# Two first blocks on one load of the mixer weights, FFN weights put back in thirds, conversions tied to banks

## The chip, the cores and the metric

The kernel runs on all 8 cores of one Trainium2 chip. Each core works on its own part of the sequences and no core talks to another. The metric is the device time of the slowest core in microseconds (us). The cores of one die are 0 to 3, of the other 4 to 7.

## What is computed

A bidirectional encoder of two layers over 1024 channels, applied with shared weights to two batches. Each layer is:

```
h = rmsnorm(x, g_pre_mix)
u = h @ w_in                    # [pool P | conv B | conv C | conv V | gate_a | gate_b], 6 x 1024 columns
y_a = pool_scale * concat_g( (centred_mean_w(u_pool_g) - u_pool_g) @ pool_w[g] ),  w in 2, 4, 8, 16
y_b = B * dwconv3_centred(C * V)
m = sigmoid(gate_a) * y_a + sigmoid(gate_b) * y_b
x = x + rmsnorm(m @ w_out, g_post_mix)
f = rmsnorm(x, g_pre_ffn)
hid = silu(f @ w_ffn_gate) * (f @ w_ffn_up)          # 2816 hidden channels
x = x + rmsnorm(hid @ w_ffn_down, g_post_ffn)
```

Inputs and outputs are f32; the matrix products are made in bf16 with f32 sums.

## The kernel before

Each core has three sequences of 2048 positions (u = 0, 1, 2). Channels lie on the 128 partitions, positions on the free axis. A sequence is cut into blocks of 512 positions; in layer 0 the third one is cut into five blocks of 414 (the last 408), since it needs a halo. `_phases()` lists them: 13 blocks of layer 0, then 12 of layer 1, numbered p = 0 to 24.

A block goes through four stages. `mixer(p)` runs over eight column groups c of 128 channels; `front(c)` projects V, C and the pooled part (the pool matrix is folded into the projection, see below) and does the pooling and the convolution on VectorE (DVE), and `gates(c)` projects the two gates and B and makes column c of m. In the code `gates(c - 1)` follows `front(c)`. `w_out(p)` projects m back; `gate_up(p)` runs over 22 units j of the hidden channels; `down(p)` projects them back over eight columns. The norms between are lists of small steps (`prep_steps`, `chain_mix`, `chain_ffn`), put into `back` by `defer` and run one by one from `tick`, which every projection calls: one step for every 8 matmuls, after a first delay in matmuls. `drain_tag` runs what is left. The blocks are interleaved: mixer(p), gate_up(p - 1), w_out(p), down(p - 1), so block 0 and block 1 each run their own mixer.

Every engine has its own instruction stream in the order in which the Python code emits it (`Sched`); waits are worked out from the buffers read and written. SP's stream issues plain loads and stores, GpSimd's (POOL) the casting ones and some additions, ScalarE's (ACT) the loads and stores of x.

Weights come in units through one ring of 19712 bf16 columns per partition (`RING`, 5.05 MB). A first pass of the code records the order of the units (`rec`), the second one issues each as soon as there is room (`try_issue`, called from `pump` in `load_unit` and `release`). Units are "vc" (V and C, 2048 columns), "gb" (both gates and B, 3072), "od" (w_out, 1024), "gu" (gate and up, 2048), "dd" (down, 2816), "cs" (folded pool projection, 1024), "pt" and "pw" (for the folding). In layer 0 the first use of a unit casts it from the f32 input into the ring on GpSimd's queue; the same call then stores it as bf16 to DRAM on SP's queue (`half`, tiles hvc, hgb, hod, hgu, hdd), and all later uses read that copy. `precompute(l, g)` folds the pool matrix of group g into the pooled projection; in layer 0 the result stays in `stage` (the memory of of_t) for block 0 and goes to `wcs` for the others. All four groups are done ahead of block 0's `prep_steps`.

For layer 1 the bf16 copies are made ahead by 54 DMAs from DRAM to DRAM on GpSimd's queue (`convert`), in the order vc, gb, od, gu, dd: six in each gate_up(p - 1) of p = 2 to 10, at j = 2, 5, 8, 11, 14, 17. They wait for nothing but GpSimd's stream.

Of the kernel before, what the change touches and what calls it, by code (L numbers as in the profile page):

```python
# [9 lines left out]
ALU = mybir.AluOpType  # L10
# [122 lines left out]
def build_nc():  # L133
# [21 lines left out]
    with contextlib.ExitStack() as es:  # L155
# [33 lines left out]
        def emit_all(S, plan, rec):  # L189
# [6 lines left out]
            HID = [Buf() for _ in range(JC)]  # L196
            TB_ = [Buf() for _ in range(10)]
# [12 lines left out]
            st = {"bank": 0, "sg": 0, "sq": 0}  # L210
# [71 lines left out]
            def load_unit(kind, l, i, nel, off=0):  # L282
                u = ringst["unit"]
                ringst["unit"] = u + 1
                if plan is None:
                    rec.append((kind, l, i, off, nel))
# [152 lines left out]
            def load_x(p):  # L439
# [9 lines left out]
                if p == 0:  # L449
                    edge_x(0)  # L450
                    for k in range(0, KC, 2):
                        S.dma("sp", (lambda q, k=k: q.dma_start(out=xt[:, k:k + 2, lo:hi],
                                                                in_=src[:, k:k + 2, d0 + lo:d0 + hi])),
                              ("x0", k), writes=xb[k:k + 2])
                    return
# [13 lines left out]
            def prep_steps(p, eng):  # L469
# [17 lines left out]
                def hk(k):  # L487
                    r = cell["r"]
                    stt(hm_t[:, k, 0:HW], xt[:, k, 0:HW], cc(gb + k), rst[r][:, 0:HW], ALU.mult, ALU.mult,
                        reads=(xb[k], RSB[r], CSB), writes=(H[k],))  # L490
                    if k == KC - 1:
                        free["rs"].append(r)
# [31 lines left out]
            def convert(l, key):  # L524

                for k, i in key:
                    nb = Buf()
                    S.dma("pool", (lambda g, k=k, i=i: g.dma_start(out=half[k][l, i], in_=full[k][0][l, i])),
                          ("cv", st.setdefault("cv", 0) % 8), writes=(nb,) + ((CVB[st["cv"] % 8],)))
                    st["cv"] += 1  # L530
                    WB[(k, l, i)] = nb
# [13 lines left out]
            def mixer(p):  # L545
# [7 lines left out]
                def front(c):  # L553
                    par = c % 2
                    g = c // 2
                    wdw = WIN[g]
                    un = load_unit("vc", l, c, 2048)
                    cv, yb, up, y = T_CV[par], T_YB[par], T_UP[par], T_Y[par]
                    b = proj(un, 0, hm_t, H, c0, CW // n, n)
                    act(sv(T(cv, c0, c0 + CW), n), pv(b, n, CW // n), AF.Copy, reads=BB(b, n), writes=(TB_[cv],))  # L560
                    b = proj(un, 1024, hm_t, H, c0, CW // n, n)
                    tt(sv(T(cv, c0, c0 + CW), n), pv(b, n, CW // n), sv(T(cv, c0, c0 + CW), n), ALU.mult,
                       reads=BB(b, n) + [TB_[cv]], writes=(TB_[cv],))
                    release(un)
                    if p == 0:
                        b = proj(None, c, hm_t, H, 0, HW // n, n)
                    else:
                        un = load_unit("cs", l, g, 1024, (c % 2) * 1024)
                        b = proj(un, 0, hm_t, H, 0, HW // n, n)
                    act(sv(T(up, 0, HW), n), pv(b, n, HW // n), AF.Copy, reads=BB(b, n) + [MISC], writes=(TB_[up],),  # L570
                        scale=psw[:, l * KC + c: l * KC + c + 1])
                    if p > 0:
# [31 lines left out]
                def gates(c):  # L604
                    par = c % 2
                    yb, y = T_YB[par], T_Y[par]
                    un = load_unit("gb", l, c, 3072)
                    ga = sigmoid(proj(un, 0, hm_t, H, o0, OW), OW)
                    tt(sgt[ga][:, 0:OW], sgt[ga][:, 0:OW], T(y, o0, o1), ALU.mult, reads=(SGB[ga], TB_[y]),
                       writes=(SGB[ga],), eng="pool")  # L610
                    gb_ = sigmoid(proj(un, 1024, hm_t, H, o0, OW), OW)
                    b = proj(un, 2048, hm_t, H, o0, OW)
                    release(un)
# [4 lines left out]
                    tt(m_t[:, c, 0:OW], sgt[ga][:, 0:OW], sgt[gb_][:, 0:OW], ALU.add,  # L618
                       reads=(SGB[ga], SGB[gb_]), writes=(M[c],))

                for c in range(KC):
                    if p == 0 and c == 4:
                        load_x(1)
                    front(c)
                    if c > 0:
                        gates(c - 1)
                gates(KC - 1)
# [90 lines left out]
            def w_out(p):  # L718
                l, OW = PH[p][0], PH[p][5]
                sm = new_sum()  # L720
                for c in range(KC):
                    un = load_unit("od", l, c, 1024)
                    b = proj(un, 0, m_t, M, 0, OW)
# [4 lines left out]
            def gate_up(p, conv):  # L728

                l, OW = PH[p][0], PH[p][5]  # L730
                drain_tag(("m", p))
                for j in range(JC):
                    if j % 3 == 2 and j // 3 < len(conv):
                        convert(1, conv[j // 3:j // 3 + 1])
                    un = load_unit("gu", l, j, 2048)
# [6 lines left out]
                    tt(hid[:, j, 0:OW], pv(bu, 1, OW), tmp, ALU.mult, reads=BB(bu) + [SGB[gi]], writes=(HID[j],))  # L742

            def down(p):
# [3 lines left out]
                for c in range(KC):  # L748
                    un = load_unit("dd", l, c, 2816)
# [6 lines left out]


            load_x(0)
            scales()
            for g in range(4):  # L760
                precompute(0, g)
            for f in prep_steps(0, "dve"):
                if f is not None:
                    f()
            todo = [(k, i) for k in ("vc", "gb", "od", "gu", "dd") for i in range(full[k][1])]
            for p in range(NPH):
                drain_tag(("p", p))
                mixer(p)
                if p + 1 < NPH:
                    defer(0, prep_steps(p + 1, "pool"), ("p", p + 1))  # L770
                if p > 0:
                    gate_up(p - 1, todo[(p - 2) * 6:(p - 1) * 6] if p >= 2 else [])
                w_out(p)
                if 2 <= p < 6:
                    precompute(1, p - 2)
                if p > 0:
                    down(p - 1)
            gate_up(NPH - 1, [])
# [152 lines left out]
```

How the kernel before makes its waits and increments, by code:

```python
        def run_stream(engine, name):  # L795
            for waits, fn, ikey, iamt in S.streams[name]:
                for key, val in waits:
                    engine.wait_ge(sems[key], val)
                if fn is not None:
                    ins = fn(engine)
                    ins.then_inc(sems[ikey], iamt)
```

## Time and profile before

| | us |
|---|---|
| three runs | 5359.32, 5524.47, 5781.13 (median 5524.47) |
| the profiled execution | 5369.17 |
| its span (slowest core, core 0) | 5367.6 |
| spans of its eight cores | 5334.1 to 5367.6 |
| PE busy | 5167.5 |
| DVE, ACT, POOL busy | 2994.5, 2914.8, 1349.8 |

All rows below are of core 0 in the profiled execution, and times in them are counted from the start of its span. Busy time of PE is modelled from matmuls that overlap, so what counts is where it is idle. PEclk is the granted clock of TensorE as a share of full speed. The DMA share is the mean busy share of the core's 16 DMA engines and can pass 1 where packets overlap.

### The profile page before, as it was taken

How to read it: one execution, taken by the hardware profiler on the slowest of the kernel's cores; microseconds unless marked ns; L12 is line 12 of the kernel's file. 1: busy time of each engine (PE TensorE's matmuls, PEld its weight loads, DVE VectorE, ACT ScalarE, POOL GpSimd, SP SyncE). 2: the span in 40 equal slices, each digit the busy share in tenths (PEclk: the TensorE clock that was granted, in tenths of full speed). 3: DMA queues.
4: the chain of work that ended last, by engine and by line, in shares of the span. 5: the costliest groups of instructions: out<-in, count | busy, mean ns of one | idle time of the engine just before them, and what ended most of it. 6: DMA issues, size and time to landing. Idle time of an engine off the chain costs nothing.

```text
span 5367.6 us, 90199 instructions; the slowest of 8 cores (5334.1 to 5367.6 us)
## 1 busy us (share of the span) xinstructions
PE 5167.5 (96%) x28488; PEld 2793.3 (52%) x28488; DVE 2994.5 (56%) x4099; ACT 2914.8 (54%) x4883; POOL 1349.8 (25%) x1153
## 2 busy tenths in 40 slices
PE   6689999999999998899999999999999999999998
PEld 4435455454554554455566455455554554555543
DVE  3546474564654754665576475474664754755633
ACT  3455554555555655555565565555655655556543
POOL 1223322133232222132213222132132131321321
PEclk8899999999999999999999999999999999999999
DMA  9698787766866868976677466465565664665654
GB/s 201 181 204 244 177 196 214 186 203 180 213 191 176 218 215 204 235 225 203 203 209 206 149 203 197 151 198 170 182 195 156 197 193 153 199 183 171 178 157 126
DMA packets 336143, 1025.25 MB, mean 191 GB/s; under 512 B 31584, under 2 KB 62432, under 8 KB 334560
## 3 DMA queue, kind: packets, MB, share of 16 engines
q1 hardware_dynamic: 244448, 804.01, 47.4%
q0 software_dynamic: 40272, 115.42, 14.2%
q10 hardware_dynamic: 50960, 100.04, 6.8%
q8 instruction: 242, 3.96, 0.3%
q14 instruction: 221, 1.81, 0.1%
HBM read 949.49 MB, written 164.76 MB: 208 GB/s over the span
## 4 chain that ended last, share of the span: by engine, by line
PE 86%; DMA 7%; DVE 3%; issue 1%; ACT 1%; POOL 1%; DVEq 0%; POOLq 0%; ACTq 0%; SPq 0%
PE ps L359 86%; DMA ring<-hgu 4%; DMA hvc<-ring 1%; DVE tm L374 1%; DMA ring<-wgu 1%; DVE hf_t L377 1%; DVE sg L374 1%; DMA ring<-hod 1%; DVE tm L377 1%; DMA ring<-pwd 0%; DMA hgu<-ring 0%; DVE of_t L377 0%; ACT sg L371 0%; DMA ring<-wvc 0%; POOL ac L374 0%
## 5 line engine op out<-in xcount | busy, mean ns | idle before, releaser
L359 PE MATMUL ps<-hm_t,ring 128*128 128x258 bf16 (+7 forms) x13312 | 2028.7, 315 | 34.0 <-DVE tm L374 16.7
L359 PE MATMUL ps<-hf_t,ring 128*128 128x512 bf16 (+2 forms) x8800 | 1846.6, 372 | 57.0 <-DMA ring<-hgu 45.7
L359 PEld LDWEIGHTS ps<-hm_t,ring 128*128 128x128 bf16 x13312 | 1303.8, 98 | 747.8 <-issue 43.1
L359 PEld LDWEIGHTS ps<-hf_t,ring 128*128 128x128 bf16 x8800 | 862.5, 98 | 1029.7 <-issue 76.3
L374 DVE TENSOR_TENSOR sg<-ps,sg 128x512 f32<-128x512 f32 (+2 forms) x750 | 501.4, 668 | 943.1 <-ACT sg L371 928.4
L374 POOL TENSOR_TENSOR ac<-ac,sq 128x512 f32<-128x512 f32 (+5 forms) x444 | 519.9, 1172 | 1920.6 <-ACT sq L371 1903.0
L359 PE MATMUL ps<-hid,ring 128*128 128x512 bf16 (+2 forms) x4400 | 921.3, 371 | 0.0
L371 ACT ACTIVATE sg<-ps 128x512 f32<-128x512 f32 (+2 forms) x950 | 544.2, 573 | 627.5 <-PE ps L359 609.5
L371 ACT ACTIVATE sg<-sg,onef 128x512 f32<-128x512 f32 (+2 forms) x950 | 670.1, 705 | 89.5 <-ACT sg L371 2.2
L359 PEld LDWEIGHTS ps<-hid,ring 128*128 128x128 bf16 x4400 | 430.5, 98 | 481.9
L371 ACT ACTIVATE sg<-sg 128x512 f32<-128x512 f32 (+2 forms) x950 | 582.8, 614 | 89.0 <-ACT sg L371 2.6
L374 POOL TENSOR_TENSOR sg<-sg,tm 128x512 f32<-128x512 f32 (+2 forms) x200 | 282.4, 1412 | 1282.0 <-ACT sg L371 744.8
L377 DVE SCALAR_TENSOR_TENSOR om_t<-om_t,cs,rs 128x512 f32<-128x512 f32 (+2 forms) x200 | 235.0, 1206 | 579.1 <-ACT rs L371 579.1
L374 DVE TENSOR_TENSOR tm<-tm 128x512 f32<-128x512 f32 (+7 forms) x500 | 439.5, 879 | 31.6 <-DVE tm L374 0.5
L371 ACT ACTIVATE of_t<-ps 128x512 f32<-128x512 f32 (+3 forms) x216 | 125.7, 582 | 567.2 <-PE ps L359 566.8
L377 DVE SCALAR_TENSOR_TENSOR tm<-tm,cs 128x512 f32<-128x512 f32 (+2 forms) x400 | 293.0, 732 | 222.6 <-ACT tm L371 201.4
L374 DVE TENSOR_TENSOR hid<-ps,sg 128x512 bf16<-128x512 f32 (+2 forms) x550 | 369.1, 671 | 59.6 <-PE ps L359 2.8
L359 PE MATMUL ps<-m_t,ring 128*128 128x512 bf16 (+2 forms) x1600 | 343.1, 376 | 25.1 <-DMA ring<-hod 19.8
L371 ACT ACTIVATE tm<-ps,psw 128x528 f32<-128x528 f32 (+2 forms) x200 | 136.4, 682 | 403.0 <-PE ps L359 402.9
L374 DVE TENSOR_TENSOR ac<-ac,sq 128x512 f32<-128x512 f32 (+3 forms) x156 | 180.6, 1158 | 289.7 <-ACT sq L371 284.4
L374 POOL TENSOR_TENSOR x_t<-x_t,om_t 128x512 f32<-128x512 f32 (+2 forms) x200 | 291.7, 1464 | 59.9 <-DVE om_t L377 59.9
L359 PEld LDWEIGHTS ps<-m_t,ring 128*128 128x128 bf16 x1600 | 157.5, 99 | 207.0 <-issue 35.5
(51 smaller groups left out, 2436.8 us busy)
## 6 DMA issues: line engine op xcount, KB each, us to landing
ring<-hgu SPq DMA_DIRECT2D x476, 512.0 KB, 4.3
ring<-hgb SPq DMA_DIRECT2D x161, 768.0 KB, 7.5
ring<-hdd SPq DMA_DIRECT2D x170, 704.0 KB, 4.2
ring<-hvc SPq DMA_DIRECT2D x169, 512.0 KB, 5.3
ring<-wcs SPq DMA_DIRECT2D x192, 256.0 KB, 5.2
ring<-hod SPq DMA_DIRECT2D x187, 256.0 KB, 3.8
yout<-x_t ACTq DMA_DIRECT2D x12, 2048.0 KB, 16.1
yout<-of_t POOLq DMA_DIRECT2D x48, 512.0 KB, 11.7
```

The lines of the kernel that those rows point to most:

```text
L359: ins = pe.matmul(out_ap, lhsT=pairs[i][0], rhs=pairs[i][1], start=(i == 0), stop=(i == n - 1))
L371: S.op("act", (lambda a: a.activation(out=out, in_=in_, func=func, **kw)), reads=reads, writes=writes)
L374: S.op(eng, (lambda v: v.tensor_tensor(out=out, in0=in0, in1=in1, op=op)), reads=reads, writes=writes)
L377: S.op("dve", (lambda v: v.scalar_tensor_tensor(out=out, in0=in0, scalar=scalar, in1=in1, op0=op0, op1=op1)), reads=reads, writes=writes)
```

## The change

**Start.** `first_two()` takes the place of block 0's own start. x of block 0 and of block 1 are both loaded first, on SP, and the first weight load waits for half of block 0's x (`was = X[0][0:4]`). Block 0's squares and rstd come first, then the folding of group 3 alone; the other groups are folded ahead of columns 5, 3 and 1. `mixer` is split into `mixer_parts`, which gives `front` and `gates` for given buffers. Columns 7, 6, 5, 4, 3 are done for block 0 and then block 1 on the same unit; columns 2, 1, 0 for block 0 alone; then w_out(0); then columns 2, 1, 0 of block 1 (`tail`) on units read back from the bf16 copies. Block 1's normalized input `hm1` and block 0's m (`m0`) lie in the memory of hid, unused until gate_up(0). Both blocks use the folded projection from `stage`. chain_mix(0) starts after 8 matmuls instead of 40. From block 2 on the order is that of before.

**Put back.** `load_unit` gets `keep`. In gate_up and down a unit j (c) of layer 0 is stored as bf16 by block 0 only if j % 3 == 0, by block 1 if j % 3 == 1, by block 2 if j % 3 == 2; until it is stored, each block casts it from f32 again.

**Conversions.** They run in p = 4 to 12 instead of 2 to 10, still six for each p: three in `gates` (c = 0, 3, 6) and three in `gate_up` (j = 3, 10, 17). Each waits on GpSimd's queue for the bank of the projection just emitted (`after=BB(b)`): in gates for the product that reads it, in gate_up for its matmuls.

```diff
@@ try_issue
-                kind, l, i, off0, nel = plan[u]
+                kind, l, i, off0, nel, keep = plan[u]
-                    was = [ob for (od, s0, s1, ob) in old
+                    was = X[0][0:4] if u == 0 else []
+                    was = was + [ob for (od, s0, s1, ob) in old
                            if (s0 < q0 + w and s1 > q0) or od == d - NWSEM]
-                if cast and kind in full:
+                if cast and keep and kind in full:
@@ tick
-                q = max(1, nmm // 8)
+                q = max(1, nmm // st["rate"])
@@ convert
-            def convert(l, key):
-                for k, i in key:
+            def convert(b):
+                if todo and st["conv"]:
+                    k, i = todo.pop(0)
                     nb = Buf()
-                    S.dma("pool", (lambda g, k=k, i=i: g.dma_start(out=half[k][l, i], in_=full[k][0][l, i])),
-                          ("cv", st.setdefault("cv", 0) % 8), writes=(nb,) + ((CVB[st["cv"] % 8],)))
+                    S.dma("pool", (lambda g: g.dma_start(out=half[k][1, i], in_=full[k][0][1, i])),
+                          ("cv", q), writes=(nb, CVB[q]), after=BB(b))
@@ gates, w_out, gate_up, down
+                    if c in (0, 3, 6):
+                        convert(b)
-                defer(40, chain_mix(p, sm), ("m", p))
+                defer(40 if p else 8, chain_mix(p, sm), ("m", p))
-                    if j % 3 == 2 and j // 3 < len(conv):
-                        convert(1, conv[j // 3:j // 3 + 1])
-                    un = load_unit("gu", l, j, 2048)
+                    un = load_unit("gu", l, j, 2048, keep=p > 2 or j % 3 == p)
+                    if j in (3, 10, 17):
+                        convert(bu)
-                    un = load_unit("dd", l, c, 2816)
+                    un = load_unit("dd", l, c, 2816, keep=p > 2 or c % 3 == p)
@@ the order of the blocks
+            def first_two():
+                load_x(0)
+                load_x(1)
+                scales()
+                steps = [prep_steps(0, "dve"), prep_steps(1, "dve", hm1, H1)]
+                nsq = len(steps[0]) - KC
+                parts = [mixer_parts(0, None, None, m0, M0), mixer_parts(1, hm1, H1)]
+                run(steps[0][:nsq])
+                precompute(0, 3)
+                run(steps[0][nsq:])
+                both = (7, 6, 5, 4, 3)
+                seq = [(b, c) for c in both for b in range(2)] + [(0, 2), (0, 1), (0, 0)]
+                tail = [(1, 2), (1, 1), (1, 0)]
...
+                for v, (b, c) in enumerate(seq):
+                    if v == 1:
+                        run(steps[1][:nsq - 6])
+                        gates(0, 0, 7)
+                        run(steps[1][nsq - 6:])
+                    front(v, b, c)
+                    if v > 1:
+                        gates(v - 1, *seq[v - 1])
+                gates(len(seq) - 1, *seq[-1])
+                w_out(0, m0, M0)
+                st["rate"] = 5
+                for v in range(len(tail) + 1):
+                    if v < len(tail):
+                        front(v, *tail[v])
+                    if v > 0:
+                        gates(v - 1, *tail[v - 1])
+                st["rate"] = 8
...
-            for g in range(4):
-                precompute(0, g)
...
-            for p in range(NPH):
+            first_two()
+            defer(150, prep_steps(2, "pool"), ("p", 2))
+            gate_up(0)
+            w_out(1)
+            down(0)
+            for p in range(2, NPH):
                 drain_tag(("p", p))
+                st["conv"] = 4 <= p < 13
                 mixer(p)
```

## Rows read from the trace of the kernel before

**Rows 1.** The page, part 1: busy time, share of the span, instructions.

```profile
PE 5167.5 (96%) x28488; PEld 2793.3 (52%) x28488; DVE 2994.5 (56%) x4099; ACT 2914.8 (54%) x4883; POOL 1349.8 (25%) x1153
```

**Rows 2.** Table by windows, the start by stage; columns in the first line.

```profile
core 0: us, PE busy (x) PEld busy (x) DVE busy (x) ACT busy (x) POOL busy (x), PEclk, DMA share, GB/s
0.00:50.92 50.92, 14.02 (x66) 8.74 (x67) 12.00 (x27) 16.77 (x27) 9.44 (x21) 0.73 0.96 178
50.92:164.20 113.28, 90.33 (x576) 58.35 (x577) 54.35 (x83) 45.23 (x72) 20.61 (x26) 0.92 1.00 223
164.20:295.81 131.61, 104.94 (x644) 64.75 (x645) 83.56 (x107) 66.70 (x109) 44.33 (x39) 0.89 0.58 162
295.81:414.55 118.74, 96.55 (x420) 41.29 (x419) 38.94 (x56) 56.87 (x92) 26.58 (x36) 0.89 1.03 219
414.55:452.75 38.20, 38.20 (x178) 17.32 (x177) 14.96 (x13) 13.73 (x25) 21.73 (x18) 1.00 0.96 254
```

**Rows 3.** What PE waited for, 0 to 453 us: total, times, longest.

```profile
PE ps L359 <- DMA ring<-hod: 19.8, 4, 15.5
PE ps L359 <- DVE tm L374: 16.7, 3, 7.9
PE ps L359 <- DVE hm_t L377: 13.5, 2, 6.7
PE ps L359 <- DVE m_t L374: 5.3, 1, 5.3
```

**Rows 4.** Table by windows of later stages, columns as in the first one.

```profile
452.75:537.41 84.66, 84.61 (x580) 56.41 (x578) 70.09 (x92) 48.67 (x78) 17.69 (x14) 1.00 0.83 237
614.78:668.54 53.76, 53.76 (x258) 25.15 (x257) 16.34 (x15) 24.25 (x45) 26.52 (x21) 1.00 0.52 166
753.71:841.23 87.52, 78.42 (x355) 34.94 (x354) 37.73 (x55) 48.19 (x77) 12.95 (x16) 0.96 0.85 179
1202.06:1278.26 76.20, 76.20 (x356) 34.62 (x355) 36.53 (x53) 48.57 (x77) 13.81 (x17) 1.00 0.63 168
1494.66:1546.67 52.01, 52.01 (x242) 23.58 (x241) 16.35 (x15) 21.96 (x40) 26.55 (x21) 1.00 0.50 147
2211.83:2290.33 78.50, 63.52 (x354) 34.83 (x353) 35.60 (x60) 44.54 (x83) 11.36 (x15) 0.93 0.94 212
2332.51:2400.70 68.19, 68.19 (x387) 37.73 (x386) 54.30 (x86) 38.88 (x72) 14.64 (x13) 1.00 0.94 263
2400.70:2462.48 61.78, 61.78 (x354) 34.54 (x353) 35.51 (x60) 44.49 (x83) 8.21 (x9) 1.00 0.61 186
```

**Rows 5.** What PE waited for in the whole span: total, times, longest.

```profile
PE ps L359 <- DMA ring<-hgu: 45.7, 8, 15.2
```

**Rows 6.** Timeline of POOL in gate_up(9), from 2211 us: start, length, what.

```profile
2211.07 1.06 POOL L374 TENSOR_TENSOR sg<-sg,tm 128x414 f32<-128x414 f32 x1 [7.66 <-ACT sg L371]
2214.84 1.07 POOL L374 TENSOR_TENSOR sg<-sg,tm 128x414 f32<-128x414 f32 x1 [2.70 <-ACT sg L371]
2221.17 0.58 POOL L528 DMA_DIRECT2D hdd<-wdd  x1
2228.05 2.50 POOL L528 DMA_DIRECT2D hdd<-wdd  x5
```

**Rows 7.** DMA queues, 2232 to 2262 us: packets, MB, share of 16 engines.

```profile
q0 software_dynamic: 224, 3.47, 86.4%
q1 hardware_dynamic: 352, 1.30, 17.7%
```

**Rows 8.** DMA queues, 290 to 390 us (gate_up(0)).

```profile
q0 software_dynamic: 3113, 10.57, 69.0%
q1 hardware_dynamic: 3588, 11.26, 34.0%
```

**Rows 9.** DMA issues, 0 to 50 us: size of one, median us to landing.

```profile
x_t<-xin SPq DMA_DIRECT2D x4, 520.0 KB, 19.6
```

**Rows 10.** Timeline of DVE in the head: last square sum, then hm.

```profile
42.63 0.71 DVE L374 TENSOR_TENSOR sm<-ac,sq 128x528 bf16<-128x528 f32 x1 [0.17 <-DVE ac L374]
45.82 5.52 DVE L377 SCALAR_TENSOR_TENSOR hm_t<-x_t,cs,rs 128x528 bf16<-128x528 f32 x8 [2.48 <-ACT rs L371]
```

**Rows 11.** Timeline of PE: second rstd of chain_mix(0); start of the last gate_up.

```profile
230.23 0.59 PE L359 MATMUL ps<-sm,ones 128*128 128x512 bf16 x1 [12.90 <-DVE sm L374]
5229.41 10.27 PE L359 MATMUL ps<-hf_t,ring 128*128 128x512 bf16 x40 [6.59 <-DVE hf_t L377]
```

More of the change, by code:

```diff
@@ L196, in emit_all @@
             HID = [Buf() for _ in range(JC)]
+            hm1 = hid[:, 0:9, :].rearrange("p j n -> p (j n)")[:, 0:KC * WX].rearrange("p (k n) -> p k n", k=KC)
+            m0 = hid[:, 9:9 + KC, :]
+            H1 = [Buf() for _ in range(KC)]
+            M0 = [Buf() for _ in range(KC)]
             TB_ = [Buf() for _ in range(10)]
@@ L208, in emit_all @@
             WB = {}
-            st = {"bank": 0, "sg": 0, "sq": 0}
+            st = {"bank": 0, "sg": 0, "sq": 0, "cv": 0, "conv": False, "rate": 8}
+            todo = [(k, i) for k in ("vc", "gb", "od", "gu", "dd") for i in range(full[k][1])]
             free = {"ac": list(range(NAC)), "rs": list(range(NRS))}
@@ L280, in pump, with load_unit @@
                     pass
-            def load_unit(kind, l, i, nel, off=0):
+            def load_unit(kind, l, i, nel, off=0, keep=True):
                 u = ringst["unit"]
@@ L448, in load_x @@
                 d0 = a - PAD + HALO
[L449 to L454, printed above, removed]
+                if p < 2:
+                    if p == 0:
+                        edge_x(0)
+                    step = 2 + 2 * p
+                    for k in range(0, KC, step):
+                        S.dma("sp", (lambda q, k=k: q.dma_start(out=xt[:, k:k + step, lo:hi],
+                                                                in_=src[:, k:k + step, d0 + lo:d0 + hi])),
+                              ("x0", p, k), writes=xb[k:k + step])
                     return
@@ L488, in hk @@
                     r = cell["r"]
-                    stt(hm_t[:, k, 0:HW], xt[:, k, 0:HW], cc(gb + k), rst[r][:, 0:HW], ALU.mult, ALU.mult,
-                        reads=(xb[k], RSB[r], CSB), writes=(H[k],))
+                    stt(hm[:, k, 0:HW], xt[:, k, 0:HW], cc(gb + k), rst[r][:, 0:HW], ALU.mult, ALU.mult,
+                        reads=(xb[k], RSB[r], CSB), writes=(HB[k],))
                     if k == KC - 1:
@@ L543, in proj, with mixer_parts @@
                 return b
-            def mixer(p):
+            def mixer_parts(p, hm=None, HB=None, mt=None, MB=None):
+                hm, HB = (hm_t, H) if hm is None else (hm, HB)
+                mt, MB = (m_t, M) if mt is None else (mt, MB)
                 l, u, first, last, a, OW = PH[p]
@@ L617, in gates, with mixer @@
                        reads=(SGB[gb_], TB_[yb]), writes=(SGB[gb_],))
[L618 to L624, printed above, removed]
+                    tt(mt[:, c, 0:OW], sgt[ga][:, 0:OW], sgt[gb_][:, 0:OW], ALU.add,
+                       reads=(SGB[ga], SGB[gb_]), writes=(MB[c],))
+                    if c in (0, 3, 6):
+                        convert(b)
+                return front, gates
+            def mixer(p):
+                l = PH[p][0]
+                front, gates = mixer_parts(p)
+                for c in range(KC + 1):
+                    if c < KC:
+                        front(c, c % 2, load_unit("vc", l, c, 2048))
                     if c > 0:
-                        gates(c - 1)
-                gates(KC - 1)
+                        gates(c - 1, (c - 1) % 2, load_unit("gb", l, c - 1, 3072))
             def chain_mix(p, sm0):
@@ L755, in down, with run @@
                 defer(40, chain_ffn(p, sm), ("f", p))
-            load_x(0)
-            scales()
-            for g in range(4):
-                precompute(0, g)
[L762 to L765, printed above, removed]
-            for p in range(NPH):
+            def run(steps):
+                for f in steps:
+                    if f is not None:
+                        f()
@@ new lines, in first_two, with front, gates @@
+            def first_two():
[5 more added lines that the diff above has]
+                parts = [mixer_parts(0, None, None, m0, M0), mixer_parts(1, hm1, H1)]
+                unit = {}
+                run(steps[0][:nsq])
[4 more added lines that the diff above has]
+                tail = [(1, 2), (1, 1), (1, 0)]
+                def front(v, b, c):
+                    if b == 0 and c % 2 == 1 and c < 7:
+                        precompute(0, c // 2)
+                    if ("vc", c) not in unit:
+                        unit["vc", c] = load_unit("vc", 0, c, 2048)
+                    parts[b][0](c, v % 2, unit["vc", c], b == 1 or c not in both)
+                    if b == 1 or c not in both:
+                        del unit["vc", c]
+                def gates(v, b, c):
+                    if ("gb", c) not in unit:
+                        unit["gb", c] = load_unit("gb", 0, c, 3072)
+                    parts[b][1](c, v % 2, unit["gb", c], b == 1 or c not in both)
+                    if b == 1 or c not in both:
+                        del unit["gb", c]
+                for v, (b, c) in enumerate(seq):
[15 more added lines that the diff above has]
+                st["rate"] = 8
@@ L770, in emit_all @@
                     defer(0, prep_steps(p + 1, "pool"), ("p", p + 1))
-                if p > 0:
-                    gate_up(p - 1, todo[(p - 2) * 6:(p - 1) * 6] if p >= 2 else [])
+                gate_up(p - 1)
                 w_out(p)
-                if 2 <= p < 6:
+                if p < 6:
                     precompute(1, p - 2)
-                if p > 0:
-                    down(p - 1)
-            gate_up(NPH - 1, [])
+                down(p - 1)
+            gate_up(NPH - 1)
             down(NPH - 1)
```

52 lines of the change are left out of this document (27 added, 25 removed).

## Prediction, before the run

> **What bounds the kernel now.** I read the page's engine table first: TensorE (PE) is busy 96% of the span and no other engine is near it [rows 1]. So the kernel can only become shorter where PE sits idle or runs at the lower clock, and I looked for those places by stage.
>
> The table by stage of the start [rows 2] splits the first 452.75 us at the borders of the work: the head up to the first projection, block 0's mixer, block 0's w_out with block 1's mixer, block 0's gate_up with block 1's w_out, block 0's down. PE is busy in 344 us of them (the rows' sum), at a granted clock of 0.73 to 0.92 except in the last. The DMA column names the limit: 0.96 to 1.03 in the head, the first mixer and gate_up, and 0.58 in the stretch between, so DMA is full where weights come as f32 and has slack where block 1 reads the bf16 copies just written. The waits of that part [rows 3] name both kinds: a DMA (hod) and chains through DVE.
>
> The same table for later stages [rows 4] gives the steady lengths: a 512-wide mixer 84.66 us, gate_up 76.20, w_out with down 52.01; down alone is 38.20 [rows 2], so w_out is 13.81. A 414-wide mixer takes 68.19 and a gate_up 61.78. PE is never idle there; yet some gate_ups are longer: 87.52 and 78.50 [rows 4]. Four of them hold nearly all of the 45.7 us in which PE waited for ring<-hgu [rows 5]. GpSimd's timeline shows why: six layer-1 conversions start within 10 us, five of them within 2.5 [rows 6], and while they run the conversion queue takes 86.4% of the DMA engines and the loads move 1.30 MB in 30 us [rows 7]. A 414-wide gate_up needs 22 units of 0.524 MB in 61.78 us, or 5.6 MB in 30.
>
> **Prices.** From the window of gate_up(0) [rows 8], 100 us long: casting loads moved 10.57 MB in 69.0 us of all engines (153 kB/us), plain DMAs 11.26 MB in 34.0 (331 kB/us). A gu or vc unit (0.524 MB) then costs 3.42 us cast and 1.58 plain, gb (0.786) 5.14 and 2.38, dd (0.721) 4.71 and 2.18, od 1.71 and 0.79.
>
> **The start, part by part.** *Head.* All four precomputes stood ahead of block 0's squares on ScalarE; now only group 3, behind them. The first weight load waits for half of x0, so x0 (2.13 MB) lands sooner: in 6.4 us at the plain rate, 19.6 as now [rows 9]; I take about 10. Then eight square sums at 0.88 us and 2.5 us to the first hm, then 5.5 us for the eight hm columns [rows 10]: first projection near 24 instead of 50.92 (bounds 21 and 35). Its units, pt, pw and vc (1.18 MB, 7.7 us), land by then although x1's second 2.13 MB runs beside them. *Block 1's preparation* now stands on DVE behind column 7's front. Its squares (7 us), rstd (2.5), the three products of gates(0,7) and eight hm (5.5) leave PE idle some 16 us after the first column (24 + 10.6 + 2 for the low clock = 37): block 1 starts at about 53. This replaces the 13.5 us that PE waited for hm_t before [rows 3].
>
> *Shared columns.* A column and block costs PE 84.66/8 = 10.6 us; a pair 21.2. Its DMA is now 3.42 + 5.14 cast and 1.58 + 2.38 put back = 12.5 us a pair, where block 0 alone had 12.5 against 10.6. So DMA leaves the path: twelve further columns 127 us, three precomputes 5.3 (w_out and down with one take 53.76 us, without 52.01 [rows 4]): 185. *w_out(0)* waits for the last m as before, 5.3 [rows 3], and takes 13.8: 204. *Tail:* three columns 31.7 us; chain_mix(0) now runs here. Its second rstd stands 16 steps behind the first, and PE waited 12.9 us for it [rows 11]; tick(8) gives one step at rate 5 as at 8, so I keep 12.9. What is late next is hf: only nine projections are left after that rstd, and I take 5 us of the 6.6 that PE waits where no work lies between [rows 11]. gate_up(0) starts at 254 (295.81 before).
>
> *gate_up(0) to down(0).* Per unit DMA needs 3.42 + 1.58/3 = 3.95 us where it was 5.0; PE needs 3.46. The ring holds 9 units (19712/2048), full at the start since DMA had slack in the tail; the other 13 take 51 us of the 76.2. Then w_out(1) 13.8 and down(0) 38.2, where a dd unit needs 4.71 + 0.82 of DMA against 4.78. The hod loads still stand behind the store of unit 21 on SP's queue; I put 5 us of the former 19.8 there [rows 3]. End: 388, against 452.75. **Gain 65.** Bounds: up to there now 32.5 MB are cast and 35.6 MB (x, stores, reloads) moved plainly, 212 + 107 = 319 us; counted like that, the former 378 shows as 397 (the DMA column of rows 2 times the lengths), so 335 is the floor of DMA alone, 53 below my end: chains and PE set it. If the three waits for DVE (16, 12.9, 5) double, the gain is 31; with no wait but the head's, the end is 24 + 169 + 5.3 + 13.8 + 76.2 + 13.8 + 38.2 = 340 (gain 112).
>
> **Conversions.** Paced, each waits for a bank in its stage: three in a mixer, three in a gate_up, seven units (20 to 24 us) apart. Idle for hgu is 45.7 us [rows 5]; each of the four long stages also had 1.7 to 2.2 us more PE time than its clean twin at a lower clock [rows 4], 8 together: 54. One conversion takes 0.524 MB of a queue that moved 3.47 MB in 26 us [rows 7], 3.9 us (dd 5.4). The ring's 5.05 MB is 15 us of plain loads, so a single one is covered. **Gain 54**, bounds 20 and 55. GpSimd now waits up to one product for the bank; queued behind it are the next column's gate product and chain_mix's additions, needed a column (8 to 10 us) later, so I cost the waits at nothing. If that cover failed, each would cost PE what DVE is late.
>
> **Put-back in thirds.** gate_up(1) casts 14 units, stores 7 and reads 8 plain: 48 + 11 + 13 = 72 us of DMA against 76.2; gate_up(2) casts 7: 24 + 11 + 24 = 59. down(1) casts five dd, 24 + 7 + 7 = 38 against 38.2. No conversion runs in these blocks now. Nothing over a full ring, but the nearest row at such a load, gate_up(0), ran over [rows 2]: I take 6 us, bounds 0 and 25. hm1 and m0 lie in hid, whose first write waits for their last read, long over: nothing.
>
> **Sum.** The profiled execution took 5369.17 us (span 5367.6 and 1.6 around it): 5369 - 65 - 54 + 6 = **5256 us**, ratio 0.979. The three runs shown go from 5359 to 5781 with a median of 5524; I predict for an execution like the profiled one.
>
> **Rivals.** *B, the start is bound by chains.* With block 1 prepared on DVE and chain_mix(0) in a shorter tail, those three waits may double: gain 31. For it: PE waited for DVE's tm in the first mixer too [rows 3]; against it: that mixer ran at a DMA share of 1.00 [rows 2]. 5369 - 31 - 54 + 6 = **5290**.
> *C, conversions find no slack in 414-wide mixers.* 30 of the 54 now fall into the five blocks of that width, whose mixers already show a DMA share of 0.94 without any [rows 4]: 64 + 3 x 3.9 to 5.4 = 76 to 80 against 68.2. The lead of 15 us covers that once and the gate_up after it (0.61) gives it back. If the lead isn't there, each of five blocks loses 8 to 12: **5306**. The Trainium skill (DMA: Bandwidth & Descriptors, Queues, rings and completion order) says that an engine takes turns between queue rows, a whole packet from each; by it a conversion's long packets hold the loads for its whole length, alone or in a burst, 12 to 16 us of lead per mixer, and C is the likelier. The trace leans to it: 224 packets against 352 [rows 7].
> *D, fewer waits than I put:* start 95, put-back nothing: **5220**.
> *E, slower: GpSimd held by the bank waits.* Of 54 waits each that makes a gate product late stops PE through m and the banks. From 113/54 = 2.1 us each the gain is gone; at 4.2 each it ends at **5370** and beyond. Against it: GpSimd idles 2.7 to 7.7 us ahead of a gate product [rows 6], and PE loses at most 0.05 us in those mixers [rows 4].
>
> **Chances.** Forecast 0.56 (its own range 5235 to 5275), B 0.18, C 0.16, D 0.06, E 0.04. About 2% (107 us) is what a measurement here can tell from no change; 5262 is its border. Of the forecast 0.46 lies below it, with D 0.06: faster 0.52. Same: B, C and the rest of the forecast, 0.44; slower E, 0.04. Range: D's 5220 to just over C's price, 5312, which leaves out E and the ends.
>
> **What would show it.** First projection near 24 us, a gap of 10 to 20 behind the first column, then PE near 20 of 20 us to about 185; gate_up(0) at about 254, mixer(2) at about 388 (before 452.75); waits for hgu under 15 us; 414-wide mixers still at 68 us. It would be wrong if waits for hvc, hgb or wcs stand in those mixers, if mixer(2) starts after 410, or if gate_up(1) shows waits for wgu over 20 us.

## The result, and the profile after

Profiled, the changed kernel takes 5307.59 us where the kernel before took 5369.17. Over the runs that are compared its time is 0.9896 of the time before [0.9867, 0.9925]: some 56 us faster, inside 2%, and short of the forecast of 5256 us (0.979). Comparisons leave out runs in which one die ran at a lower clock throughout; of a profile with such a die only the other die is read.

Span of each core in the profiled run of the kernel after:

```profile
core 0: 5306.0 us, clock 0.990
core 1: 5264.7 us, clock 0.993
core 2: 5261.8 us, clock 0.993
core 3: 5280.9 us, clock 0.992
core 4: 5286.7 us, clock 0.991
core 5: 5254.6 us, clock 0.993
core 6: 5253.5 us, clock 0.993
core 7: 5294.1 us, clock 0.991
```

Cores 2, 5 and 6 end between 5254 and 5262, where the forecast stood, cores 5 and 6 from a lower start: they ended at 5334.1 and 5344.6 before, so they gained 80 and 91 us, not the 113 that were forecast for core 0. The metric is the slowest core, and in each pair (0 and 1, 2 and 3, and so on) one is 19 to 41 us behind. Before, the eight lay within 34 us; now within 53.

The start on core 0, by stage, against [rows 2] (columns as there; the first two lines are the head to the first projection and the first column of block 0, then the shared columns, w_out(0) with block 1's tail, gate_up(0), w_out(1), down(0)):

```profile
core 0: us, PE busy (x) PEld busy (x) DVE busy (x) ACT busy (x) POOL busy (x), PEclk, DMA share, GB/s
0.00:29.45 29.45, 4.17 (x18) 2.36 (x19) 12.21 (x27) 9.11 (x15) 5.72 (x14) 1.00 0.91 207
29.45:57.59 28.14, 11.42 (x75) 7.04 (x76) 17.73 (x27) 12.03 (x20) 1.79 (x2) 0.74 1.02 215
57.59:196.03 138.44, 134.42 (x913) 90.51 (x913) 89.21 (x124) 75.06 (x120) 30.05 (x36) 0.98 0.66 161
196.03:263.05 67.02, 50.38 (x283) 28.76 (x283) 38.76 (x45) 32.89 (x55) 29.69 (x27) 0.87 0.72 168
263.05:349.33 86.28, 76.52 (x354) 34.52 (x355) 38.26 (x56) 48.36 (x76) 19.01 (x27) 0.97 0.93 181
349.33:366.38 17.05, 16.06 (x65) 6.58 (x65) 0.00 (x0) 7.60 (x14) 7.18 (x8) 0.88 1.01 229
366.38:404.58 38.20, 38.20 (x178) 17.31 (x177) 15.01 (x13) 13.74 (x25) 21.73 (x18) 1.00 0.81 192
```

mixer(2) starts at 404.58 (before 452.75): 48.2 us gained, 65 forecast. In the shared columns PE is busy 134.42 of 138.44 us at a DMA share of 0.66, where block 0 alone had 90.33 of 113.28 at 1.00 [rows 2]; this core of the change did what it says.

Behind that point core 0 needs 5306.0 - 404.58 = 4901.4 us (before 5367.6 - 452.75 = 4914.9): 13.4 gained, 48 forecast (54 less 6). Core 6 starts mixer(2) at 393.78 and needs 4859.7, which is 3 us more than a kernel without any conversion (a4 below). The difference is in the 414-wide blocks. The time from the start of mixer(p) to that of mixer(p + 1) shows it, in us, read from PE's timeline:

| p | core 0 | core 4 | core 7 | core 6 | a4, core 0 |
|---|---|---|---|---|---|
| 8 | 196.5 | 194.3 | 195.7 | 193.8 | 193.8 |
| 9 | 177.9 | 177.5 | 177.6 | 172.3 | 172.2 |
| 10 | 186.6 | 178.0 | 175.4 | 172.4 | 172.1 |
| 11 | 180.4 | 176.1 | 178.0 | 172.2 | 172.2 |
| 12 | 189.0 | 186.1 | 187.0 | 177.6 | 177.3 |

In these five rows core 0 loses 43 us against a4, core 4 24, core 7 26 and core 6 less than 1; in every other row from mixer(2) to mixer(24) each core of the changed kernel agrees with a4 within 0.5 us. Mixer(10) and gate_up(9) on core 0, then on core 6 (columns as above):

```profile
2064.80:2133.00 68.20, 68.20 (x388) 37.73 (x387) 54.29 (x86) 38.70 (x72) 15.92 (x15) 1.00 0.99 244
2133.00:2209.25 76.25, 65.47 (x354) 35.33 (x353) 37.22 (x60) 45.34 (x83) 10.80 (x13) 0.93 0.79 212
```

```profile
2045.49:2113.69 68.20, 68.20 (x388) 37.72 (x387) 54.29 (x86) 38.66 (x72) 15.92 (x15) 1.00 0.94 259
2113.69:2175.68 61.99, 61.94 (x355) 34.45 (x354) 37.25 (x60) 44.75 (x83) 10.76 (x13) 1.00 0.95 238
```

The mixers take the same time. On core 0 DMA is 0.99 busy in it and moves 244 GB/s, on core 6 0.94 busy and 259; the gate_up behind takes 76.25 us on core 0 and 61.99 on core 6 (61.78 where nothing is converted [rows 4]). PE's timeline on core 0 (start, length, what, in brackets the idle time before it and its releaser) names the weights (hgu, the bf16 copies for gate_up), and PE's waits over the span their sum (total, times, longest; [rows 5] before):

```profile
2141.69 7.44 PE L367 MATMUL ps<-hf_t,ring 128*128 128x414 bf16 x32 [2.93 <-DMA ring<-hgu]
2149.82 5.76 PE L367 MATMUL ps<-hf_t,ring 128*128 128x414 bf16 x32 [0.69 <-ACT sg L379]
2162.92 46.49 PE L367 MATMUL ps<-hf_t,ring 128*128 128x414 bf16 x256 [7.17 <-DMA ring<-hgu]
...
PE ps L367 <- DMA ring<-hgu: 25.8, 9, 7.2
PE ps L367 <- ACT sg L379: 7.4, 4, 3.6
```

Core 6 has no wait for hgu, core 1 1.2 us in all, with the same conversions. What differs is how long the loads of hgu take. On both cores SP issues the first one for gate_up(9) 20.8 us before that stage begins (SP's timeline, then what the view of the tile hgu gives from issue to landing; core 0, core 6, and core 0 of the kernel before in its gate_up(10), where nothing is converted):

```profile
2112.18 73.27 SPq L266 DMA_DIRECT2D ring<-hgu  x24
DMA to landing us min/median/max: 4.5/19.1/36.8
```

```profile
2092.87 58.22 SPq L266 DMA_DIRECT2D ring<-hgu  x24
DMA to landing us min/median/max: 7.4/14.8/19.3
```

```profile
DMA to landing us min/median/max: 3.4/4.5/11.9
```

The longest landing lies within those 20.8 us on core 6 and beyond them on core 0; over the eight cores, in this stage, it is 19.3 to 23.4 us on the early core of each pair (1, 2, 5 and 6) and 24.4 to 36.8 on the late one. On core 0 all nine such waits stand in the gate_ups behind the 414-wide mixers p = 9 to 12; none stands in the 512-wide blocks p = 4 to 7, which convert at the same pace.

### The profile page after: what moved, and what is told of

It reads as the page before. It is cut to its first block, busy times and chain, and to the rows that moved or that the text cites. A ratio compares the mean times of both kernels' runs of the same rounds, so it can differ in the third digit from the quotient of the medians.

```text
span 5306.0 us, 90221 instructions; the slowest of 8 cores (5253.5 to 5306.0 us)
## 1 busy us (share of the span) xinstructions
PE 5155.7 (97%) x28488; PEld 2790.3 (53%) x28488; DVE 3001.3 (57%) x4106; ACT 2917.8 (55%) x4883; POOL 1362.5 (26%) x1175
## 4 chain that ended last, share of the span: by engine, by line
PE 90%; DMA 4%; DVE 3%; issue 1%; ACT 1%; POOL 0%; DVEq 0%; POOLq 0%; ACTq 0%; SPq 0%
PE ps L367 90%; DMA ring<-hgu 2%; DVE tm L382 1%; ACT sg L379 1%; DVE tm L385 1%; DVE sg L382 1%; DVE hf_t L385 0%; DMA ring<-wgu 0%; DVE of_t L385 0%; DMA ring<-wvc 0%; DMA ring<-hod 0%; ACT tm L379 0%; ACT sq L379 0%; POOL ac L382 0%; DMA hgu<-ring 0%
## 5 line engine op out<-in xcount | busy, mean ns | idle before, releaser
L367 PE MATMUL ps<-hm_t,ring 128*128 128x258 bf16 (+6 forms) x12736 | 1935.0, 314 | 6.7 <-ACT sg L379 3.6
L367 PE MATMUL ps<-hf_t,ring 128*128 128x512 bf16 (+2 forms) x8800 | 1847.0, 372 | 44.0 <-DMA ring<-hgu 25.8
L367 PEld LDWEIGHTS ps<-hm_t,ring 128*128 128x128 bf16 x12736 | 1243.5, 98 | 686.6 <-issue 10.4
L367 PE MATMUL ps<-hid,ring 128*128 128x512 bf16 (+3 forms) x4912 | 1013.5, 368 | 15.6 <-DVE hid L385 8.8
L367 PEld LDWEIGHTS ps<-hid,ring 128*128 128x128 bf16 x4912 | 483.5, 98 | 535.3 <-issue 19.3
L382 DVE TENSOR_TENSOR tm<-tm 128x526 f32<-128x526 f32 (+8 forms) x500 | 435.5, 871 | 31.6 <-DVE tm L382 0.5
L367 PE MATMUL ps<-m_t,ring 128*128 128x512 bf16 (+2 forms) x1536 | 324.5, 372 | 9.7 <-DMA ring<-hod 8.7
```

The costliest lines, as they stand in the source:

```text
L367: ins = pe.matmul(out_ap, lhsT=pairs[i][0], rhs=pairs[i][1], start=(i == 0), stop=(i == n - 1))
L382: S.op(eng, (lambda v: v.tensor_tensor(out=out, in0=in0, in1=in1, op=op)), reads=reads, writes=writes)
```

## Experiments

Edits are on the changed kernel unless said otherwise. "Behind the start" is a core's span less the start of its mixer(2).

**a1_start_only**: only the new start; conversions and put-back as before.

```diff
-                    un = load_unit("gu", l, j, 2048, keep=p > 2 or j % 3 == p)
+                    if j % 3 == 2 and j // 3 < 6:
+                        convert(None)
+                    un = load_unit("gu", l, j, 2048, keep=True)
... (down likewise; no after=BB(b); p = 2 to 10)
```

> The changed kernel with its start (two blocks on one load) but with the conversions and the put-back of before: six unpaced conversions in each gate_up of blocks p = 2 to 10, every unit stored by block 0. Theory S (narrow supply: the start gave 48 us on core 0 and the conversions lost most of what they should have given, because the 414-wide blocks have no DMA to spare): mixer(2) starts between 405 and 425 us, since gate_up(0) has 14 more stores of 1.58 us, and the waits for hgu stay near the 45.7 us of before; ratio to the kernel before 0.991 to 0.995. Rival T (the put-back in thirds is what holds the gain back, by its extra casts): then without it this kernel is as fast as the changed one or faster, ratio 0.990 or less.

Profiled 5341.6 us, another run 5343.46, beside 5355.58 to 5422.98 for the kernel before. mixer(2) starts at 413 to 425 us over the cores (392.9 to 409.0 with thirds, 441.2 to 456.5 before): by the mean of the eight cores the two first blocks are worth 29 us ahead of mixer(2), the thirds 20 more, so the thirds did not hold the gain back. PE waits 21.6 to 42.8 us for hgu (25.7 to 45.7 before).

**a2_paced_only**: on the kernel before, only the paced conversions.

```diff
+                    if c in (0, 3, 6):
+                        convert(b)
... (gates; gate_up likewise for j in (3, 10, 17); p = 4 to 12, after=BB(b))
```

> The kernel before with nothing but the conversions of the changed one: paced by banks, three in a mixer and three in a gate_up, p = 4 to 12. Theory S: on the slowest core the long gate_ups of p = 3, 4 and 6 become clean, but new waits for hgu of 20 to 30 us stand in the 414-wide blocks; the slowest core gains 10 to 25 us, the best cores 25 to 35; ratio 0.995 to 0.998. Rival T (pacing itself is worth its 54 us and something in the new start or in the thirds takes it back): ratio 0.990 or less and hgu waits under 10 us on every core.

The ratio to the kernel before is 0.9934 [0.9886, 0.9982], with cores from 5302.8 to 5341.0. The core that ends first gains 31 us (before 5334.1), the one that ends last 27 (5367.6); waits for hgu of up to 18.9 us, and for hgb of up to 5, stand mostly on the late cores. The slowest core gained a little more than expected, and the waits are a little shorter. They come with these places for the conversions; the new start is not needed for them.

**a3_conv_down**: the three conversions of each mixer go into `down`.

```diff
-                    if c in (0, 3, 6):
-                        convert(b)
... (in gates; in down, behind out_evac:)
+                    if c in (1, 3, 5):
+                        convert(b)
```

> The changed kernel with the three conversions of each mixer moved to down (after columns 1, 3 and 5); those in gate_up stay. Down has a DMA share near 0.5 to 0.6 and mixers of 414 have 0.94. Theory S: waits for hgu under 5 us on every core, mixers of 414 at 68 us and gate_ups of 414 at 62 to 63, slowest core near 5265 us, ratio 0.980 to 0.984. Rival U (a conversion costs the loads its time wherever it stands, 54 of them): waits for hgu stay at 15 us or more on the slow cores and the time at 5290 or more.

The ratio to the kernel before is 0.9833 [0.9793, 0.9874], with runs of 5276.72 to 5283.03 where the changed kernel has 5301.1 and 5307.59; its interval and the changed kernel's overlap by 0.0007. No core waits for hgu at all. Mixer(10), gate_up(9) and w_out with the part of down up to 2238 us, on its slowest core, core 1 (columns as above):

```profile
2065.28:2134.31 69.03, 68.36 (x388) 37.65 (x387) 55.50 (x86) 39.19 (x73) 15.24 (x14) 1.00 0.98 252
2134.31:2196.09 61.78, 61.78 (x355) 34.54 (x353) 35.19 (x60) 44.31 (x82) 9.66 (x11) 1.00 0.81 232
2196.09:2238.26 42.17, 42.17 (x242) 23.58 (x241) 13.28 (x15) 18.87 (x41) 22.68 (x24) 1.00 0.75 198
```

gate_up is back at 61.78 us with six conversions in the block as before. Three now lie where DMA showed a share of 0.50 in a 512-wide block without them [rows 4]. The mixer is still 0.98 busy, so its share alone does not tell; what fell is the time of the hgu loads from issue to landing, to a median of 7.5 us here (19.1 on core 0 of the changed kernel).

The places in down are not free either. On six cores the time from mixer(6) to mixer(7) is 3.5 to 9.8 us longer than in a4. There ScalarE stores a finished block of x (2 MB), which lands 18.5 to 29.5 us after its issue (11.4 to 17.6 in the changed kernel); on core 1 ScalarE waits 12.95 us for it.

**a4_no_conv**: no conversions.

```diff
-                    src = full[kind][0][l, i] if cast else half[kind][l, i]
+                    src = full[kind][0][l, i] if cast else half[kind][0, i]
... (and convert issues no DMA)
```

> The changed kernel without any conversion: layer 1 reads the bf16 copies of layer 0, so its weights are those of layer 0 and that part of the computation is left out. It is the floor for the placing of conversions. Theory S: no waits for hgu, all eight cores within 5245 to 5265 us, ratio 0.978 to 0.982, and a3_conv_down within 10 us of it. Rival U: this kernel is more than 25 us faster than a3_conv_down. If the cores still differ by 40 us here, the conversions are not what parts them.

The ratio to the kernel before is 0.9815 [0.976, 0.987], with cores from 5249.8 to 5265.9; behind the start each needs 4857 to 4858 us. That is the floor: on core 0 conversions cost 4901 - 4857 = 44 us in the changed kernel and 58 before, so 54 was a fair size of what was to be had. a3 needs 5 to 22 us more (4862 to 4879), and the slowest cores of the two profiles are 16 us apart, where 10 were expected; the ratios differ by 0.0018, far less than the intervals are wide. The pairs differ here too, by 11 to 16 us, nearly all of it ahead of mixer(2).

**a5_conv_512**: all conversions in p = 2 to 7, nine for each, none in 414-wide blocks.

```diff
-                    if c in (0, 3, 6):
+                    if c in (0, 2, 4, 6):
... (gate_up: j in (2, 6, 10, 14, 18); p = 2 to 7)
```

> The changed kernel with all 54 conversions in the six 512-wide blocks p = 2 to 7, nine for each (four in the mixer, five in gate_up), paced by banks as before; none in the 414-wide ones. Theory S: a 512-wide mixer has a DMA share near 0.8 and gives room; waits for hgu under 8 us, most of them in p = 2 and 3, whose gate_ups still cast weights; slowest core 5265 to 5285 us. If the number per block or the mixer as such is the cause, waits over 20 us stand in p = 2 to 7.

The profiled run took 5344.23 us, a miss. What PE waited for in 673 to 850 us (mixer(3) and gate_up(2)) on core 1, one of the slowest:

```profile
PE ps L367 <- DMA ring<-hgu: 15.7, 3, 10.6
PE ps L367 <- DMA ring<-hgb: 7.9, 2, 7.2
```

In 420 to 673 us another 15.9 stand for hgu. On this core DMA is 0.94 busy in both stretches, and 0.78 from 1010 to 1700 us. From 1010 us on hgu isn't waited for on any core, and hgb on four of them, 2.2 to 10.5 us. So width alone doesn't decide: 512-wide blocks 4 to 7 nearly carry nine conversions, blocks 2 and 3, ahead of and in which thirds are still cast in gate_up and down, do not. That fits a limit set by what DMA already does in the stage.

**a6_seam**: gate_up's conversions later, so that the one behind a mixer's last is not 12 us away.

```diff
-                    if j in (3, 10, 17):
+                    if j in (6, 13, 20):
```

> The changed kernel with the three conversions of gate_up at j = 6, 13, 20 instead of 3, 10, 17: the last one of a mixer and the first of the gate_up behind it are now 21 us apart instead of 11; nothing else moves. Rival U2 (two conversions too close at that seam make the stall): waits for hgu under 5 us on all cores. Theory S (the 414-wide mixer with two conversions and the x traffic has used up the ring's lead before gate_up begins): waits for hgu or hgb of 10 us or more stay on one core of each pair, at the first units of gate_up.

Its one run took 5308.4 us, nothing gained. Waits stay on the late cores (0: 7.7 for hgu and 9.6 for hgb; 4: 15.8 and 3.4), cores 1 and 5 have none. The distance at the seam between the stages is not the cause.

**b1_no_head_wait**: the first weight load does not wait for x0.

```diff
-                    was = X[0][0:4] if u == 0 else []
+                    was = []
```

> The changed kernel without the wait of the first weight load for half of block 0's x. In the changed kernel that load was issued at 11.35 us, after ScalarE had read x, and the first fold waited 8.8 us for pw. Theory: the loads start at about 2 us, pw lands near 15, and the first projection comes at 24 to 26 us instead of 29.45. Rival: x of block 0 then shares the engines with the casts and lands near 20 us as in the kernel before; the first projection comes at 30 us or later.

Read on cores 0 to 3. PE's first projection starts at 47.2 to 48.6 us (29.45 on core 0 of the changed kernel): this wait is worth some 19 us there. mixer(2) starts at 422 to 427 (396.2 to 404.6 on these cores). DMA issues, first of this kernel, then of the changed one (size of one, median us to landing; 19.6 before [rows 9]):

```profile
x_t<-xin SPq DMA_DIRECT2D x4, 520.0 KB, 22.9
```

```profile
x_t<-xin SPq DMA_DIRECT2D x4, 520.0 KB, 7.5
```

**c1_head**: the first weight load waits for half of x0 to land, not for its readers, and x1 is loaded later.

```diff
+                was = [LANDED(q) for q in X[0][0:4]] if u == 0 else []
+                load_x(1, X[0][4:8])      # behind block 0's squares
```

> The changed kernel with the first weight load waiting only for the landing of half of block 0's x, not for ScalarE's reads of it, and with block 1's x issued only after ScalarE has read the other half. Theory: the first load is issued near 7 instead of 11.35 us and has the engines for itself for some us; pw lands near 17 instead of 25, and the first projection comes at 24 to 25 us instead of 29.45. Block 1's x lands near 35 us, in time for its sums. Rival: block 1's x is then too late, and block 1 starts after 57.6 us, so that nothing is won.

The first projection starts at 23.71 us, but block 1 only at 67.13 (57.59 in the changed kernel), since x1 is loaded late, and mixer(2) starts at 402 to 420 us; 5314.98. The forecast's 24 us can be had, but in this order not with its 53.

**b2_squares_first**: block 1's squares ahead of block 0's first column on DVE.

```diff
+                run(steps[1][:nsq - 6])
                 for v, (b, c) in enumerate(seq):
                     if v == 1:
-                        run(steps[1][:nsq - 6])
```

> The changed kernel with block 1's square sums put ahead of block 0's first column in the streams of ScalarE and DVE, where DVE was idle from 24 to 33 us, instead of behind it. Theory: of the two waits in front of block 1's first column (7.9 us for the sums and 8.8 us for hm) the first goes, and block 1 starts at about 50 instead of 57.6 us, mixer(2) some 6 to 8 us earlier. Rival: x of block 1 lands near 25 us, so the sums hold up ScalarE and DVE ahead of block 0's own column, whose pool and conv work comes later; then block 1 starts at 55 us or later.

Block 1 starts at 56.85 us on core 0 (57.59) and the time is 5322.63, in a single run: nothing gained. The wait only changes its name: one of 13.92 us for block 1's hm, which stands on DVE behind the first column's work, in place of 7.91 and 8.79.

**b3_unit21**: the thirds are turned, in gate_up alone, so that block 0 does not store unit 21.

```diff
-... keep=p > 2 or j % 3 == p)
+... keep=p > 2 or (j + 2) % 3 == p)
```

> The changed kernel with the thirds turned by one: block 0 stores the units j and c with (j + 2) % 3 == 0, so unit 21, the last of gate_up, is no longer stored by block 0 and the loads of hod do not queue behind its store on SP. Theory: the wait for hod (8.7 us on core 0, up to 11.8 on others) falls under 2 us and w_out(1) runs at full clock, mixer(2) starts 8 to 12 us earlier on the slow cores. Rival: the hod loads are late for want of DMA bandwidth beside the dd casts; then the wait stays over 5 us.

Read on cores 4 to 7: PE waits 0 to 2.6 us for hod (0 to 11.8 on these cores of the changed kernel, where the 11.8 is core 7's), mixer(2) starts at 394.4 to 400.5 (392.9 to 409.0). SP issues the loads of hod at 325 to 331 us on cores 4, 5 and 7 (335.50 on core 0 and 341.52 on core 7 of the changed kernel). hgu stays, with 17.7 and 28.3 us on cores 5 and 7.

**b4_all**: a3, b3 and b2 together.

> Three edits on the changed kernel together: conversions of the mixers moved to down (as in a3_conv_down), the thirds turned by one (as in b3_unit21), block 1's square sums ahead of block 0's first column (as in b2_squares_first). Theory: a3's 5277 to 5281 us on the slowest core less 8 to 12 us for the hod wait and 0 to 8 for the sums: 5258 to 5272 us, ratio 0.980 to 0.983, faster than a3_conv_down and the changed kernel. Rival: the slow core of each pair is late for reasons that these edits don't touch; then the ratio stays at 0.983 or above.

The ratio to the kernel before is 0.9816 [0.9775, 0.9858], with runs of 5272.28, 5289.65 and 5312.05. The interval lies apart from the changed kernel's; from a3 alone it can't be told, so the 8 to 12 us expected from b3's edit are not seen. The profiled run (5312.05), read on cores 0 to 3, shows where they went: hod is issued early (325 to 328 us on cores 0, 1 and 3) and PE no longer waits ahead of w_out(1), but within it, 7.5 to 9.4 us on these three, since the loads take a median of 19 to 20 us to land. mixer(2) starts at 399.8 to 406.2.

## Why the prediction was wrong

**Conversions: the step that failed.** "The ring's 5.05 MB is 15 us of plain loads, so a single one is covered" and, against C, "the gate_up after it (0.61) gives it back". On that cover the gain was put at 54; core 0 shows 13.4, with nothing lost to the put-back. Six conversions in a 414-wide mixer and the gate_up behind it are not single ones for a mixer whose DMA is 0.94 busy without any [rows 4]. On core 0 the loads of hgu landed up to 36.8 us after issue, with 20.8 us between the first issue and the stage that reads them, so the lead was spent early in gate_up. The gate_up should have repaid the debt in time; it did on cores 1 and 6 (DMA 0.93 and 0.95 busy in gate_up(9), PE not waiting for it there) and did not on cores 0, 3 and 7 (25.8, 11.8 and 14.0 us for hgu). That is rival C's mechanism, with the time lost in the gate_up behind the mixer, and on one core of a pair. On core 0 behind the start 48 - 13.4 = 34.6 us are missing, and 65 - 48.2 = 16.8 in it: 5256 + 34.6 + 16.8 = 5307. C's price for the five blocks, 8 to 12 us each, is near the 43 us that core 0 lost in them; that its 5306 also meets the time is chance, since it had no part for the start and 6 us for the put-back. The waits for hgu are 25.8 of the 44 us above the floor; 7.4 for ScalarE's sg go with them, and the clock falls (0.93 in the row above). On core 4 only 4.1 of 26 us bear that name; 24 of the 26 lie in the same five blocks, 9.9 of the waits are for ScalarE's sg, and I can't assign the rest. a3 shows the place to be the cause: with the mixers' conversions moved to down the waits for hgu are gone. a4 gives the floor, a6 takes the distance at the seam out. Spread out, they cost nothing that can be measured where DMA has room, as put: the 512-wide blocks p = 4 to 7, which are within 0.5 us of a4.

Nor is the pacing "seven units (20 to 24 us) apart" everywhere. The conversions in POOL's timeline in mixer(10) on core 0, with the first of gate_up(9) as the last line:

```profile
2080.60 0.53 POOL L542 DMA_DIRECT2D hgu<-wgu  x1 [2.02 <-PE ps L367]
2108.75 1.50 POOL L542 DMA_DIRECT2D hgu<-wgu  x1
2137.07 0.58 POOL L542 DMA_DIRECT2D hgu<-wgu  x1 [3.61 <-ACT sg L379]
2149.69 0.55 POOL L542 DMA_DIRECT2D hgu<-wgu  x1 [0.67 <-PE ps L367]
```

28 us lie between those of the mixer, 12.6 between its last and gate_up's first; a6 shows that this distance did not decide. The mixer's third comes 4 us after gate_up(9) has begun (2133.00), so two run in the mixer and four in the gate_up. a3 moved all three of the mixer's, and no run parts the two from the third.

**The rule beside C**, in the Trainium skill (DMA: Bandwidth & Descriptors, Queues, rings and completion order: an engine takes turns between queue rows, a whole packet from each), gave C more weight than I did. Cores 0, 3 and 7 agree with what it would make of these blocks, cores 1 and 6 with the same conversions do not (1.2 and 0 us for hgu); no run shows the turns themselves.

**The start: right in kind, 17 us too much.** By stage on core 0, forecast and measured (the forecast's parts add up to 387, put as 388):

- Head: 24, measured 29.45. x0 landed in 7.5 us as put ("about 10"), yet the first weight load was issued at 11.35, since it waits for ScalarE's reads of x0 as well, and pw came 8.8 us late:

```profile
11.35 0.72 POOL L266 DMA_DIRECT2D ring<-wpt  x1 [10.65 <-ACT sq L379]
...
25.63 3.57 PE L367 MATMUL ps<-ring 128*128 128x256 bf16 x16 [8.78 <-DMA ring<-pwd]
```

- Block 1's start: 53, measured 57.59, all of it from the head. The gap put at 16 us is there, as 7.91 and 8.79:

```profile
48.20 0.60 PE L367 MATMUL ps<-sm,ones 128*128 128x264 bf16 x2 [7.91 <-DVE sm L382]
57.59 6.53 PE L367 MATMUL ps<-hid,ring 128*128 128x258 bf16 x32 [8.79 <-DVE hid L385]
```

- Shared columns with the last gates and m: 185 + 5.3 - 53 = 137.3, measured 138.4. "DMA leaves the path" held.
- w_out(0) with the tail: 13.8 + 31.7 + 12.9 + 5 = 63.4, measured 67.0. B's doubling did not come: the second rstd took 8.8 us of waiting (12.9 put) and hf 3.7 (5 put), with 5.2 for two waits that had no term.
- gate_up(0): 76.2 and 5 for hod, measured 86.28, 8.69 of it for hod, which stands on SP behind the stores as said (the rows are SP's queue, then PE):

```profile
262.53 72.62 SPq L273 DMA_DIRECT2D hgu<-ring  x7
335.50 4.34 SPq L266 DMA_DIRECT2D ring<-hod  x8
...
349.33 5.70 PE L367 MATMUL ps<-m_t,ring 128*128 128x512 bf16 x16 [8.69 <-DMA ring<-hod]
```

  The place behind the stores is one part of the cause: b3 takes one store away, the loads are issued earlier, and the wait ahead of w_out(1) goes. How long the loads take to land is the other part, and there b4 shows up to 9.4 us of waits within w_out(1) with the same store gone.
- w_out(1): 13.8, measured 17.05, at a clock of 0.88 and a DMA share of 1.01. down(0): 38.2, measured 38.20.

**Put-back: 6 us put, nothing measured on core 0.** No wait for weights stands between mixer(2) and 673 us. a5 shows how near it is: with conversions in those blocks 15.9 us come up for hgu on core 1.

**GpSimd behind its bank waits (rival E)** did not happen: the mixers with conversions take 68.20 us like those without. E's price does not add up as it stands: 54 waits of 2.1 us already end at 5370, and 4.2 us each would do so only for 27 of them.

**The choice behind both errors** was to read core 0 alone and to predict a maximum over eight. Cores 2, 5 and 6 met the forecast's time, cores 5 and 6 in part by luck, as they were 33 and 23 us ahead of core 0 before the change too; a forecast of the slowest has to add what splits the pairs. Of that, 11 to 16 us come up without any conversion (a4); what the changed kernel has beyond them goes away with a3, whose pairs lie 3 to 18 us apart and whose eight cores 27.

## What to carry to other kernels

Place background transfers by the DMA share of each stage. Here a stage at 0.94 had room for paced ones on some cores and not on others, and the bill came in the stage behind it; half of them moved to a stage at 0.50 left 5 to 22 us above the floor instead of up to 44. Look for what else uses DMA next to the new place, as the store of x did in a3. Where several cores decide the time by their slowest, read the waits of all of them before a stall is called covered. At the start of this kernel, holding back the weight loads until half of the first input had landed and been read was worth more (19 us at the first projection) than the time that they lost.

## What was not expected of the hardware

In nearly every pair one core is late, and which one it is changes: 0, 3, 4 and 7 in the profile above, 1, 3, 5 and 7 in the changed kernel's other run that is compared (5262.7, 5287.1, 5256.5, 5287.0, 5260.1, 5289.0, 5264.1 and 5299.6 us for cores 0 to 7). The work is the same. In mixer(10) the late core's DMA moves less per us in all four pairs (0 against 1, 3 against 2, 4 against 5, 7 against 6: 244, 246, 244 and 250 GB/s against 249, 250, 254 and 259); its busy share is higher in two of them (0.99 against 0.96) and not in the others (0.95 against 0.97, 0.94 against 0.94). That the two cores of a pair share something which one gets first would fit that; it was not tried, and the cause stays open.
